# The opening of a hybrid encoder kernel: order of loads, stores, splits of x and GpSimd adds around the memory projection

### What is the reference?

```python
# D_MODEL 2048, 512 prompt rows and 32 sample rows, N_MEM 256, HEAD_DIM 128
def memory_kv(mem, g_mem, w_mem_kv, g_k_m):           # 4 heads of keys, 4 of values
    k, v = jnp.split(rmsnorm(mem, g_mem) @ w_mem_kv, 2, axis=-1)
    k = rmsnorm(k.reshape(b, n, N_HEADS_M, HEAD_DIM), g_k_m)
    return k, v.reshape(b, n, N_HEADS_M, HEAD_DIM)

def trunk_layer(x, ...):                              # once for the prompt, once for the sample
    z = rmsnorm(x, g_attn) @ w_in
    q_a, k_a, v_a, q_m, x_b, g_b = jnp.split(z, SPLITS, axis=-1)
    o_a = attn_a(rmsnorm(q_a, g_q_a), rmsnorm(k_a, g_k_a), v_a)     # 8 heads, relative bias
    o_m = softmax_attend(rmsnorm(q_m, g_q_m), mem_k, mem_v, 0.0)    # 4 heads into the memory
    xc, b_conv_new = causal_dwconv(x_b, b_conv_past, conv_b_w, conv_b_b)
    h, b_h_new = rg_lru(xc, b_h0, w_rg_a, b_rg_a, w_rg_i, b_rg_i, lru_lambda)
    x = x + jnp.concatenate([o_a, o_m, h * jax.nn.gelu(g_b)], axis=-1) @ w_out
    up, f_conv_new = causal_dwconv(rmsnorm(x, g_ffn) @ w_up, f_conv_past, conv_f_w, conv_f_b)
    val, gt = jnp.split(up, 2, axis=-1)
    return x + (jax.nn.gelu(gt) * val) @ w_down, ...
```

### What was edited?

The first weight is loaded in four pieces between the four pieces of the memory. GpSimd starts its sum of the memory's squares only when all 16 tiles are scaled. Six tiles of x are split before the memory's row factor, and then two in each of units 3 to 7 in place of four in each of 3 to 6. The second weight of the next stage is loaded, the bias table copied to its skewed form, and keys and values stored ahead of the gate weights. Values have four places; the stores of all four must have landed before ScalarE writes `sd` in the next stage. The mean of the memory's rows stands at the end of unit 2.

```diff
@@ -304,6 +304,7 @@
         dve_step = sem("dve_step")
         act_step = sem("act_step")
         mem_w_in = [sem(f"mem_w_in{n}") for n in range(U_QX)]
+        first_w_in = [sem(f"first_w_in{n}") for n in range(4)]
         mem_squared = sem("mem_squared")
         mem_scaled = sem("mem_scaled")
...
@@ -422,7 +423,7 @@
         def mem_vT(n):
-            return vT[:, n % 2 * N_MEM:(n % 2 + 1) * N_MEM]
+            return (vT[:, 0:N_MEM], vT[:, N_MEM:2 * N_MEM], sq[:, 1, 0:N_MEM], sd[:, 1, 0:N_MEM])[n]
         def mem_steps(u):
...
@@ -431,7 +432,7 @@
         def x_tiles(u):
-            return range(4 * (u - 3), 4 * (u - 2)) if u < U_QX - 1 else range(0)
+            return range(0, 6) if u == 2 else range(2 * u, 2 * u + 2)
         def form_of(k):
...
@@ -584,10 +585,12 @@
             n_early = PAR["conv_f_w"]
             sp.dma_start(par[:, 0:n_early], params[:, 0:n_early]).then_inc(params_in, 16)
-            load_mem_w(0)
             for n in range(4):
                 sp.dma_start(mem_x[:, 4 * n:4 * n + 4, :],
                              k_major(memT)[:, 4 * n:4 * n + 4, :]).then_inc(mem_in[n], 16)
+                sp.dma_start(mem_w[0][:, 4 * n * P:4 * (n + 1) * P].rearrange("p (k n) -> p k n", k=4),
+                             k_major(w_mem_kv)[:, 4 * n:4 * n + 4, 0:P]).then_inc(first_w_in[n], 16)
+            sp.dma_start(table, rel_table).then_inc(table_in, 16)
             load_mem_w(1)
             load_mem_w(2)
...
@@ -595,14 +598,30 @@
             load_mem_w(4)
             load_x(2)
-            sp.dma_start(table, rel_table).then_inc(table_in, 16)
             load_mem_w(5)
             load_x(3)
...
             load_mem_w(7)
             load(U_QX, in_w(3 * D_A))
+            load(U_QX + 1, in_w(3 * D_A + D_M))
             sp.wait_ge(spread_ready, 1)
             sp.dma_start(ext_dram.ap(), spread).then_inc(ext_stored, 16)
+            sp.wait_ge(ext_stored, 16)
+            sp.dma_start(skew_dram.ap(), bass.AP(ext_dram, P - 1, [[EXT, HA], [-1, P], [1, SEQ]])
+                         ).then_inc(skew_stored, 16)
+
+            def store_mem_k(n):
+                sp.wait_ge(normed, N_MEMK + n + 1)
+                sp.dma_start(mkT_out[n], memk[:, n, :]).then_inc(mk_out, 16)
+
+            def store_mem_v(n):
+                sp.wait_ge(tile_read, HM + n + 1)
+                sp.dma_start(mvT_out[n], mem_vT(n)).then_inc(mv_out[n % 2], 16)
+
+            for n in range(HM):
+                store_mem_k(n)
+            for n in range(HM):
+                store_mem_v(n)
             sp.wait_ge(rg_zeroed, 1)
             for g, w in enumerate((w_rg_a, w_rg_i)):
...
@@ -610,25 +629,6 @@
                                  w.rearrange("(t b) i j -> b i t j", b=2)[b]).then_inc(gates_in, 16)
             sp.dma_start(par[:, n_early:], params[:, n_early:]).then_inc(conv_f_in, 16)
-
-            def store_mem_k(n):
-                sp.wait_ge(normed, N_MEMK + n + 1)
-                sp.dma_start(mkT_out[n], memk[:, n, :]).then_inc(mk_out, 16)
-
-            def store_mem_v(n):
-                sp.wait_ge(tile_read, HM + n + 1)
-                sp.dma_start(mvT_out[n], mem_vT(n)).then_inc(mv_out[n % 2], 16)
-
-            for n in range(3):
-                store_mem_k(n)
-            load(U_QX + 1, in_w(3 * D_A + D_M))
-            store_mem_k(3)
-            for n in range(HM):
-                store_mem_v(n)
-            sp.wait_ge(ext_stored, 16)
-
-            sp.dma_start(skew_dram.ap(), bass.AP(ext_dram, P - 1, [[EXT, HA], [-1, P], [1, SEQ]])
-                         ).then_inc(skew_stored, 16)
             for m in range(1, HM):
                 for n in range(2):
...
@@ -858,6 +858,7 @@
             nc.gpsimd.memset(xb[:, 0:CB - 1], 0.0).then_inc(consts, 1)
+            pool.wait_ge(mem_scaled, KT)
             for k in range(1, KT):
                 pool.wait_ge(mem_squared, k + 1)
...
@@ -1136,6 +1137,8 @@
                 nc.scalar.activation(x_sq[k % 2], rows[:, k, :], ACT.Square).then_inc(x_squared, 1)
+            for k in x_tiles(2):
+                split_x(k)
             root(N_MEMROWS, width=N_MEM)
             for u in range(3, U_QX):
...
@@ -1145,13 +1148,15 @@
                 for n in heads:
                     root(N_MEMK + n, width=N_MEM)
+                if u == U_QX - 2:
+                    hi(U_QX)
                 for what, n in mem_steps(u):
                     if what == "v":
                         read_mem_v(n)
-                if u == U_QX - 2:
-                    hi(U_QX)
             hi(U_QX + 1)
             read_mem_v(HM - 1)
+            for n in range(2):
+                act.wait_ge(mv_out[n], 16 * 2)
             for m in range(HM):
                 u = U_QX + 2 * m
...
@@ -1495,16 +1500,13 @@
-                before = v if v >= HM else v - 1
                 if v > HM:
                     dve.wait_ge(v_out, 16 * (v - HM) + 16 * more_v)
...
                     for n in range(2):
                         dve.wait_ge(mv_out[n], 16 * 2)
-                if 2 <= v < HM:
-                    dve.wait_ge(mv_out[v % 2], 16 * (v // 2))
-                if before > 0:
-                    flips = before if v <= HM else flips_before(v - 1) + 2
+                if v >= HM:
+                    flips = HM if v == HM else flips_before(v - 1) + 2
                     dve.wait_ge(flip_ready, flips + PER_A * more_v)
                 dve.wait_ge(tile_ready, u + 1 + more)
...
@@ -1669,8 +1671,9 @@
                           ).then_inc(spread_ready, 1)
+            split_rows(0, "g_attn", 0, ROWS, tiles=x_tiles(2))
             row_factor(N_MEMROWS, sd, N_MEM)
-            for u in range(3, U_QX):
+            for u in range(3, U_QX - 1):
                 for what, n in mem_steps(u):
                     if what == "k":
...
@@ -1680,7 +1683,10 @@
                     if what == "k":
                         normalise(N_MEMK + n, memk[:, n, :], col("g_k_m"), width=N_MEM)
+            for what, n in mem_steps(U_QX - 1):
+                read_v(HM + n, n, width=N_MEM)
             lo(U_QX)
+            split_rows(0, "g_attn", 0, ROWS, tiles=x_tiles(U_QX - 1))
             read_v(U_QX - 1, HM - 1, width=N_MEM)
             lo(U_QX + 1)
...
@@ -2115,11 +2121,14 @@
             def mem_unit(u, between):
-                pe.wait_ge(mem_w_in[u], 16)
+                if u >= 1:
+                    pe.wait_ge(mem_w_in[u], 16)
                 if u >= 4:
                     pe.wait_ge(tile_read, u - 3)
                 for k in range(KT):
                     if u == 0:
+                        if k % 4 == 0:
+                            pe.wait_ge(first_w_in[k // 4], 16)
                         pe.wait_ge(mem_scaled, k + 1)
                     ins = mm(mem_bank(u), mem_w[u][:, k * P:(k + 1) * P], mem_x[:, k, :],
...
@@ -2304,7 +2313,7 @@
             def mem_between(u):
                 def between(beat):
-                    if u == 2 and beat == 1:
+                    if u == 2 and beat == 3:
                         pe.wait_ge(sums_ready, 1)
                         mean(N_MEMROWS, mean_rows[:], mem_sum, width=N_MEM)
```

### What did one profiled run look like?

How to read it: one execution, slowest core, us unless ns; L and a number is a source line. 1 busy time by engine, 2 the same in 40 slices (tenths; PEclk the granted TensorE clock), 3 DMA queues, 4 the chain that set the end, 5 groups by cost and what they waited for, 6 DMA issues and landing times.

```text
span 2366.2 us, 44817 instructions
## 1 busy us (share of the span) xinstructions
PE 2321.7 (98%) x18066; PEld 2286.9 (97%) x18066; DVE 1748.6 (74%) x2296; ACT 1116.5 (47%) x1752; POOL 307.9 (13%) x259
## 2 busy tenths in 40 slices
PE   7799999999999999999999999999999999999999
PEld 6699999999999989999999999999999999999999
DVE  5577655655523698888888888888888888787876
ACT  3355433433422355555555555555455555454643
POOL 3200000000012211111211112121121010000000
PEclk9899999999999999999999999999999999999999
DMA  9423333333353344343443434444444677686854
GB/s 272 121 81 83 88 92 101 87 87 97 94 166 113 95 114 124 112 135 115 132 124 116 131 117 130 124 122 125 122 128 141 175 182 204 161 215 152 214 146 98
DMA packets 482149, 309.88 MB, mean 131 GB/s; under 512 B 10776, under 2 KB 460184, under 8 KB 481960
## 3 DMA queue, kind: packets, MB, share of 16 engines
q1 hardware_dynamic: 473528, 289.97, 41.7%
q0 software_dynamic: 8432, 17.27, 4.5%
HBM read 255.79 MB, written 53.51 MB: 131 GB/s over the span
## 4 chain that ended last, share of the span: by engine, by line
PE 90%; DVE 4%; ACT 1%; issue 1%; DMA 0%; POOL 0%; SPq 0%; DVEq 0%; ACTq 0%; POOLq 0%
PE out L2415 20%; PE out L2417 20%; PE out L2416 20%; PE out L2110 9%; PE out L2111 9%; PE out L2113 9%; PE out L2257 1%; PE out L2200 1%; DVE ring_l L1805 1%; PE out L2215 1%; DVE xl L1473 0%; DVE t L1798 0%; ACT ring_h L1284 0%; POOL past L874 0%; PE out L2299 0%
## 5 line engine op out<-in xcount | busy, mean ns | idle before, releaser
L1805 DVE TENSOR_TENSOR ring_l<-pair,ring_h 128x1024 fp32r<-128x1024 f32 (+1 forms) x384 | 455.0, 1185 | 181.3 <-ACT ring_h L1284 181.3
L1284 ACT CAST ring_h<-pair 128x1024 fp32r<-128x1024 f32 (+1 forms) x384 | 383.3, 998 | 324.8 <-DVE pair L1832 230.9
L2110 PE MATMUL out<-xh,wh 128*128 128x272 f32 x1664 | 462.5, 296 | 1.5 <-DVE wl L1463 1.5
L2111 PE MATMUL out<-xl,wh 128*128 128x272 f32 x1664 | 449.4, 288 | 0.0
L2415 PE MATMUL out<-t,ring_h 128*128 128x272 f32 x1536 | 444.7, 290 | 4.2 <-DVE ring_l L1805 3.4
L2417 PE MATMUL out<-t,ring_l 128*128 128x272 f32 x1536 | 444.9, 290 | 0.0
L2416 PE MATMUL out<-t,ring_h 128*128 128x272 f32 x1536 | 442.7, 288 | 0.0
L2415 PE MATMUL out<-fh,ring_h 128*128 128x272 f32 x1344 | 388.0, 289 | 6.4 <-DVE fl L2027 3.3
L2417 PE MATMUL out<-fh,ring_l 128*128 128x272 f32 x1344 | 387.5, 288 | 0.0
L2416 PE MATMUL out<-fl,ring_h 128*128 128x272 f32 x1344 | 386.3, 287 | 0.0
L2113 PE MATMUL out<-xh,wl 128*128 128x272 f32 x1664 | 345.5, 289 | 0.0
(11 more groups left out here) (239 smaller groups left out, 3787.4 us busy)
## 6 DMA issues: line engine op xcount, KB each, us to landing
pair<-in_w_up SPq DMA_DIRECT2D x192, 512.0 KB, 3.9
raw<-in_w_in SPq DMA_DIRECT2D x36, 1024.0 KB, 5.5
pair<-in_w_down SPq DMA_DIRECT2D x64, 384.0 KB, 4.4
pair_d<-in_w_down SPq DMA_DIRECT2D x64, 384.0 KB, 4.5
h_forms<-fb SPq DMA_DIRECT2D x24, 816.0 KB, 5.9
fr<-h_forms SPq DMA_DIRECT2D x24, 816.0 KB, 6.4
out_yT<-stage POOLq DMA_DIRECT2D x31, 544.0 KB, 8.4
raw<-in_w_out SPq DMA_DIRECT2D x16, 1024.0 KB, 5.7
```

The costliest lines, as they stand in the source:

```text
L1284: nc.scalar.copy(ring_h[:, n % 3, 0:width(i)], weight_of(p, i)).then_inc(op_hi, 1)
L1805: v.tensor_tensor(ring_l[:, n % 3, 0:w], weight_of(p, i), ring_h[:, n % 3, 0:w].bitcast(F32), ALU.subtract).then_inc(op_lo, 1)
L2110: mm(dst, w_high, hs, start=first, stop=False)
L2111: mm(dst, w_high, ls, start=False, stop=False)
```

### What were the times without the change?

| | before |
|---|---|
| three timed runs, us | 2368.86, 2366.07, 2368.47 (median 2368.47) |
| profiled execution, us | 2367.99 (span 2366.2) |
| TensorE busy | 2321.7 us, 98% of the span |
| VectorE busy | 1748.6 us, 74% |
| ScalarE busy | 1116.5 us, 47% |
| GpSimd busy | 307.9 us, 13% |
| mean granted TensorE clock | 0.996 |

### Faster or slower?

New time over old: 0.989, so faster.

| | before | after |
|---|---|---|
| timed runs, median us | 2367.73 (2366.07 to 2368.86, 4 runs) | 2341.47 (2340.87 to 2342.01, 4 runs) |
| profiled execution, span us | 2367.99, 2366.2 | 2340.87, 2339.1 |
| first matmul of the projection of x, us | 95.05 | 70.10 |
| mean granted TensorE clock | 0.996 | 0.999 |

The kernel is faster by 26.3 us: ratio 0.989, 95% interval 0.9872 to 0.9907. The projection of x starts 24.95 us sooner.

The account below looks back on a forecast made before the run. TensorE bounds the kernel but not its opening, where it waits. The projection of x starts near 70 instead of 95.05 us (25 us), plus about one microsecond of clock: 2368.5 less 26 is 2342.5 us, range 2338 to 2351.

Parts of the forecast that it names:

- The third value's wait: End of the memory projection: TensorE's 11.56 us wait for a place goes, since four places need no store.
- The splits: Memory units: halved splits per unit bring a VectorE round to roughly 6.5 us, so TensorE sets the pace from unit 1.
- the unit's 7.07: Memory projection: a unit is 32 records, which take 7.07 us; eight units are 56.6 us of work.
- Unit 1: Second memory unit: starts near 16.5 us, after 4.2 MB at 309 GB/s (13.6 us, from about 2 us on).
- Seven units and what lies between: Opening from unit 1 to the projection of x: seven units 49.5 us, means and flips 3.5 to 4.
- The five means and three flips: Between the memory units: about half a microsecond each, 3.5 to 4 us together.
- The slow clock after a gap: First matmuls of x, slow after the idle stretch (0.60 us for the first): about one microsecond more comes back.
- The way to the other side: Queue after the opening: gate weights and x's third weight land 30 us late, about 2374 us; chance of slower 0.02.

### Why was the prediction right?

**The outcome.** 2342.5 us was forecast and 2341.47 measured, against 2367.73 before. Nearly all of it is the opening: the projection of x starts at 70.10 instead of 95.05 us, and behind it TensorE is as busy as before (594.49 against 594.51 us of the 600 from 400 to 1000).

**The main cause.** The stretch at the end of the memory projection was bound by one chain: GpSimd's sums of x, the clearing of the gate weights' place (77.80 us, for which the queue stood 28.4), gate weights, parameters and keys in the queue, the store of the first value (87.02, landed 5.33 us later), the third value, the low half of the first weight of x; TensorE stood 11.56 us on it and 1.51 more. The change cuts it twice: four places (buffers) for the four values, and the stores ahead of the gate weights in the queue. With only the queue's order put back the changed kernel takes 2350.93 us, 9.5 more; with only the two places put back, 2349.33, 7.9 more; with x split in fours again 2346.97, 5.5 more; with the first weight loaded whole and GpSimd's sum begun at once 2344.09, 2.6 more. The queue's order and the places are the two largest. The four happen to add up to 25.4 us beside the 26.3 measured for the whole, but each was taken back with the other three in place, and order and places act on the same wait, so the sum shares nothing out. The new order alone in the kernel before was not run.

**The third value's wait.** The prediction gave its removal to the four places, since they need no store. That was right as far as it went: in the kernel before, four places alone moved the start from 95.05 to 81.75 us. But the order of the queue had no term in the sum, and without it the gain does not hold: that kernel took 2360.88 us, only 7.1 less, because the second weight of x was still behind the gate weights and the third behind the skewed copy as well, and in the second unit of x TensorE waited 5.26 us for a square that ScalarE could make only after splitting a late weight. With the old order back in the changed kernel and the four places kept, TensorE waited 4.37 us for the second weight and 2.22 us for that square. The sum took a free path behind the start for granted; the new order is what made it free.

**The splits.** Two tiles a unit were to bring a round on VectorE to about 6.5 us, under the unit's 7.07; it took 6.34. That the size fits is partly luck. The prediction put two low halves at 3.3 us, at the 1.65 that one takes beside GpSimd's adds, and with reciprocal, square and key (1.74, 0.48 and 0.42) that makes 5.9, not 6.5. Measured, the first low half takes 0.79 and the second 1.38, 2.17 in all, and the round has 1.52 us of waits for ScalarE's high halves that had no term. In the kernel before it is the same: four low halves took 0.79 + 4.95 = 5.74 us, not 6.6, beside 1.52 of waits. With four tiles again the means of the keys lay 9.90 us apart and the start moved to 76.15 us.

**Unit 1.** It was to start near 16.5 us, once 4.2 MB were in; it started at 17.27, and TensorE had waited 0.98 us for just that weight. The prediction's own figures give 2 + 13.6 = 15.6 us; what was to fill the rest up to 16.5 it does not say. The 288 KB of parameters, which are issued first, are not in the 4.2 MB; at its 309 GB/s they are an estimated 0.95 us. The prediction called the first unit of the kernel before paced by VectorE's scaling, but gave no price for that. The runs give one: when GpSimd adds beside it, VectorE scales a tile in 11.85 / 16 = 0.74 us, else in 1.27 / 4 = 0.32 us, and the first unit then ends later than the second weight lands. The Trainium skill says ("SBUF — State Buffer", section "SBUF: two separate sides") that GpSimd shares a pair of ports with VectorE operations that run in a two-port mode or read two tiles from SBUF, and that whichever starts first holds the pair for its whole instruction while the other is blocked. The runs agree in this: VectorE's tile then takes about as long as a GpSimd add (11.19 / 14 = 0.80 us), and in the changed kernel, where the adds (11.99 / 14 = 0.86 us) run beside VectorE's small operations instead, a `tensor_scalar` of 128x4 takes 0.58 us, against 0.17 without them. That the shared ports are the reason is the page's account; no run separates it from another.

**Seven units and what lies between.** Forecast 53 to 53.5 us with no wait; measured 70.10 - 17.27 = 52.83 us with one of 1.37 us, for the square of the first key. That wait was not seen ahead; ScalarE splits six tiles of x before it takes the root for the memory's rows, at 35.06 us, though the mean it needs had been started at 31.19, and the low halves end only at 35.11. On the way there ScalarE stood 2.11 us for GpSimd's first sum of x. On the other side a unit takes 53.12 - 46.22 = 6.90 us from start to start, where the sum used the 7.07 of its records with the last one's tail; seven times 0.17 is 1.2 us. The five means and three flips took about 2.8 us, not 3.5 to 4. The errors offset one another, so this term, too, fits partly by luck.

**The slow clock after a gap.** About one microsecond was to come back. From the first matmul of the projection of x to the thirteenth took 97.93 - 95.05 = 2.88 us before, at 1.2 GHz of the 2.4 (granted clock 0.51 from 95 to 98 us, behind the 11.56 us in which TensorE stood; 0.43 us a record for 0.29), and 71.70 - 70.10 = 1.60 after, at a granted clock of 1.00: 1.28 us. Start and clock make 26.2 of the 27.1 us between the two spans; the last 0.9 was not followed up.

**The way to the other side.** Late stores and gate weights behind the skewed copy were to hold ScalarE for 30 us, to about 2374 us (2342.5 and 30 are 2372.5). What is behind the copy did land late: with only the two places put back, the store issued at 65.25 us behind it landed after 7.92 us. But ScalarE's next root waits for a mean at the end of the first unit of x anyway, and the last value's store was issued at 70.66 us, as that unit began; TensorE shows no wait there.

### What carries over to other kernels?

When a wait ends on a DMA, follow the queue back to what held its head: here stores and weights stood behind gate weights that waited for GpSimd's last instruction (77.80 us) and were themselves first used at 132.6. Free the buffer and reorder the queue together: four places alone moved the start but not the units behind it, and the new order with two places left 3.72 us of the wait. And when the longest wait of a stage is taken out, look at the loads of the next two units before counting the gain.

### What did the runs show of the hardware that was not expected?

- Matmuls right at TensorE's first start run at about half the pace (8 records in the 3 us from 12 on, then 15, with the first weight loaded whole) while the granted clock of that stretch is given as 1.00. Loading it in pieces started TensorE 3.9 us sooner (6.39 instead of 10.29) and put that slow stretch under the wait for the loads; even so it brought only 0.88 us at the start of the projection of x.
- How soon a store lands varies with what was issued ahead of it: 128 KB took 7.92 us behind a copy of 2 MB, 5.33 us in the kernel before, where 1 MB of weight had been issued 3.3 us ahead of it, and 1.7 us at the shortest. No run varied this alone. The Trainium skill says ("DMA: Bandwidth & Descriptors", section "Queues, rings and completion order") that each DMA engine consumes descriptors in the order of its ring; the trace agrees with that, but shows no single engine's ring.
- Two kernels that differ only in the opening can differ by more than it explains: with two places the profiled span is 9.1 us longer than the changed kernel's, of which the later start is 5.77 and the slow clock behind it 2.88 - 1.60 = 1.28. TensorE waited 5.9 us for `ring_l`, all of it behind 600 us, and 4.5 us in the changed kernel. Each is one profiled execution, and the cause stays open.
